# A weight ring of six slots instead of five, with the last up piece outside the down pieces

### What is the reference?

```python
def modulation(cond, w_mod, b_mod):
    m = jax.nn.silu(cond) @ w_mod + b_mod
    return m.reshape(cond.shape[0], N_SUB, 3, D_MODEL)

def swiglu(u, w_up, w_down):
    a, b = jnp.split(u @ w_up, 2, axis=-1)
    return (jax.nn.silu(a) * b) @ w_down

def trunk_layer(...):
    u = rmsnorm(x, ln_pre[0]) * (1.0 + sc) + sh
    x = x + 0.5 * gt * rmsnorm(swiglu(u, f1u, f1d), ln_post[0])
    ...
    mix_out, k, v = mixer(u, w_in, conv_w, lam_qk, subln_g, w_o, lambda_init, ctx_k, ctx_v)
    x = x + gt * rmsnorm(mix_out, ln_post[1])
    ...
    x = x + 0.5 * gt * rmsnorm(swiglu(u, f2u, f2d), ln_post[2])
```

### What does the change do?

The ring grows by 4,096 columns of bf16, 8 KB per partition, and the scratch in which GpSimd's transfers keep their descriptors is set to 8,192 bytes. Before the down pieces there are six slots; the sixth lies behind the down pieces. The first seven pieces get other slots, so that wmod 0 lands in a slot that nothing has used. The rotation starts at slot 2, by which the last up piece of the first layer, up1 10, comes into the sixth slot. The down pieces of the first layer start at column 0 instead of 5,632; behind them wq goes to the sixth slot, wk to column 5,632, wv to 9,728. The pieces share eight semaphores instead of six. The order of the pieces and of TensorE's work stays.

```diff
-    first = dict(zip(order, (0, 2, 1, 3, 4, 0, 1)))
+    first = dict(zip(order, (3, 5, 2, 0, 1, 4, 3)))
...
-    place, after, live, slot = {}, {}, [], 0
-    starts = [0, 4096, 8192, 12288, 16384]
+    place, after, live, slot = {}, {}, [], 2
+    starts = [0, 4096, 8192, 12288, 16384, 22528]
     for kind, i in order:
         if kind in ("dn1", "dn2"):
-            lo = 5632 * ((i + (1 if kind == "dn1" else 2)) % 4)
-            slot, starts = 0, [5632, 9728, 13824, 17920, 0]
+            lo = 5632 * ((i + (0 if kind == "dn1" else 2)) % 4)
+            slot, starts = 0, [22528, 5632, 9728, 13824, 17920, 0]
         elif (kind, i) in first:
             lo = starts[first[kind, i]]
         else:
-            lo, slot = starts[slot], (slot + 1) % 5
+            lo, slot = starts[slot], (slot + 1) % 6
...
-    nc = bass.Bass("TRN2", target_bir_lowering=False)
+    nc = bass.Bass("TRN2", target_bir_lowering=False, dynamic_dma_scratch_size=8192)
...
-        ring = sb("ring", [128, 22528], BF16)
+        ring = sb("ring", [128, 26624], BF16)
...
-        d_ring = [sem("d_ring%d" % i) for i in range(6)]
+        d_ring = [sem("d_ring%d" % i) for i in range(8)]
...
-                e.dma_start(out=ring[:, lo:lo + PCOLS[kind]], in_=piece_src(kind, i)).then_inc(d_ring[n % 6], 16)
+                e.dma_start(out=ring[:, lo:lo + PCOLS[kind]], in_=piece_src(kind, i)).then_inc(d_ring[n % 8], 16)
...
-                e.wait_ge(d_ring[n % 6], 16 * (n // 6 + 1))
+                e.wait_ge(d_ring[n % 8], 16 * (n // 8 + 1))
```

### What did one profiled run look like?

How to read it: one execution, slowest core, us unless ns; L and a number is a source line. 1 busy time by engine, 2 the same in 40 slices (tenths; PEclk the granted TensorE clock), 3 DMA queues, 4 the chain that set the end, 5 groups by cost and what they waited for, 6 DMA issues and landing times.

```text
span 934.0 us, 16401 instructions; the slowest of 8 cores (925.9 to 934.0 us)
## 1 busy us (share of the span) xinstructions
PE 872.3 (93%) x5862; PEld 477.8 (51%) x5862; DVE 377.4 (40%) x679; ACT 422.6 (45%) x734; POOL 40.7 (4%) x77
## 2 busy tenths in 40 slices
PE   2799999999999979999999997988999999999995
PEld 0347555555444654455555564443465555554455
DVE  0256522222115457717756473447522122111247
ACT  4043422222225656866888885776621111112332
POOL 3000000000000020000000000000000000000000
PEclk9999999999999999999999998999999999999998
DMA  9987787865801098256020229140074603540013
GB/s 186 183 191 108 130 125 123 148 111 97 132 0 45 3 155 172 80 102 125 2 46 2 47 36 156 37 78 14 0 136 92 124 13 63 102 85 1 23 68 136
DMA packets 19855, 81.17 MB, mean 87 GB/s; under 512 B 4160, under 2 KB 6592, under 8 KB 12992
## 3 DMA queue, kind: packets, MB, share of 16 engines
q0 software_dynamic: 12512, 68.23, 42.3%
q1 hardware_dynamic: 6864, 11.50, 3.4%
q10 hardware_dynamic: 400, 0.39, 0.1%
HBM read 132.60 MB, written 10.49 MB: 153 GB/s over the span
## 4 chain that ended last, share of the span: by engine, by line
PE 82%; DMA 5%; ACT 5%; DVE 4%; issue 3%; POOL 0%; DVEq 0%; ACTq 0%; POOLq 0%
PE ps L604 23%; PE ps L507 20%; PE ps L489 9%; PE ps L479 9%; PE ps L783 5%; PE ps L752 4%; DMA ring<-wmod 3%; PE ps L677 3%; PE ps L767 3%; DMA ring<-wv 2%; PE ps L436 2%; PE ps L698 1%; ACT R L1127 1%; DVE SC L1250 1%; ACT R L887 1%
## 5 line engine op out<-in xcount | busy, mean ns | idle before, releaser
L604 PE MATMUL ps<-R,ring 128*128 128x512 bf16 (+1 forms) x1248 | 230.1, 343 | 0.0
L507 PE MATMUL ps<-R,ring 128*128 128x512 bf16 (+2 forms) x1056 | 199.6, 351 | 6.3 <-DMA ring<-up 4.7
L604 PEld LDWEIGHTS ps<-R,ring 128*128 128x128 bf16 x1248 | 121.6, 98 | 103.5 <-issue 0.2
L507 PEld LDWEIGHTS ps<-R,ring 128*128 128x128 bf16 x1056 | 104.1, 99 | 95.6 <-issue 12.1
L479 PE MATMUL ps<-R,ring 128*128 128x512 bf16 (+1 forms) x528 | 107.5, 344 | 3.7 <-ACT R L887 3.5
L489 PE MATMUL ps<-R,ring 128*128 128x512 bf16 (+1 forms) x528 | 107.0, 345 | 0.0
L970 ACT ACTIVATE SC<-ps 128x512 bf16<-128x512 f32 (+1 forms) x72 | 37.7, 524 | 130.8 <-PE ps L604 124.9
L942 ACT ACTIVATE SC<-ps 128x512 f32<-128x512 f32 (+1 forms) x66 | 34.6, 525 | 129.4 <-PE ps L479 124.8
L1357 DVE TENSOR_TENSOR R<-ps,SC 128x512 bf16<-128x512 f32 (+1 forms) x66 | 39.8, 602 | 131.9 <-PE ps L489 122.6
L479 PEld LDWEIGHTS ps<-R,ring 128*128 128x128 bf16 x528 | 51.3, 98 | 48.6 <-issue 5.8
L489 PEld LDWEIGHTS ps<-R,ring 128*128 128x128 bf16 x528 | 51.8, 98 | 44.2 <-issue 1.3
(11 more groups left out here) (140 smaller groups left out, 738.0 us busy)
## 6 DMA issues: line engine op xcount, KB each, us to landing
ring<-up POOLq DMA_DIRECT2D x22, 1024.0 KB, 13.3
ring<-wmod POOLq DMA_DIRECT2D x18, 1024.0 KB, 14.9
ring<-dn POOLq DMA_DIRECT2D x8, 1408.0 KB, 11.7
yT<-xTs SPq DMA_DIRECT2D x17, 256.0 KB, 2.1
xTs<-xT POOLq DMA_DIRECT2D x4, 1024.0 KB, 27.2
ring<-wc POOLq DMA_DIRECT2D x4, 768.0 KB, 18.4
vout<-R SPq DMA_DIRECT2D x10, 256.0 KB, 3.0
kT<-R SPq DMA_DIRECT2D x8, 256.0 KB, 3.6
```

What stands on the lines that cost most here:

```text
L507: return e.matmul(bank(3 * half + q % 3, 258 if ext else NB[b]), lhsT=w[:, k, col:col + 128], rhs=uE[:, k, :] if ext else uB[b][:, k, :], ...
L604: mm = e.matmul(bank(g % 3, n), lhsT=w[:, k, col:col + 128], rhs=rhs[b][:, k, :], start=(k == 0), stop=(k == nk - 1))
```

### What were the times without the change?

| What | Value |
| --- | --- |
| Time, median of 3 | 933.5 us (932.74 to 934.3) |
| Profiled execution, its own time | 935.58 us |
| Its span on the slowest core (cores: 925.9 to 934.0) | 934.0 us |
| TensorE busy (PE) | 872.3 us, 93% |
| VectorE, ScalarE busy | 377.4 us, 422.6 us |
| GpSimd's transfers, share of 16 DMA engines | 42.3% |
| TensorE in the chain that ended last | 82% |
| DMA in that chain | 5% |
| First eight wv products after their wait, in that chain | 3.13 us, against 1.75 us for the next eight |

### What did the forecast say?

TensorE was taken to bound the kernel, busy for 93% of the span. The wv wait gave 1.9 us, the opening nothing, and the remaining effects roughly cancelled: 931.5 us, 8 in 10 between 929.3 and 934.0.

### Did it help?

Change in run time: +0.31%.

The changed kernel takes 936.36 us (median of 21 runs) against 933.57 us for the kernel before (21 runs, taken together with them). The ratio is 1.0031, with a 95% interval of 1.0021 to 1.0041; disturbed runs are left out of it.

The account below looks back on a forecast made before the run.

Parts of the forecast that it names:

- TensorE's two waits for weight pieces: TensorE's waits for up1 0 in the opening, left at 4.7 us, and for wv, 4.6 us, cut by 1.9.
- wq out of the way, wv sooner: After the down projection: wq lands long before, wk at 340.4 us, wv at 347.1 instead of 349.0, 1.9 us off.
- The slow clock behind the wait: First wv products: part of 1.4 us regained by a shorter pause, roughly cancelled by ScalarE's and VectorE's next-block work.
- the two terms: The wv wait, 1.9 us shorter, and the first wv products' gain, roughly cancelled by ScalarE's and VectorE's next-block work.
- The opening: Kernel start: first pieces delivered in unchanged order, wait for up1 0 stays 4.7 us; nothing waits for wmod 0.
- The way to slower: First eleven transfers: half the scratch makes GpSimd wait, early pieces some 3 us late, 935.5 us; chance of slower 0.11.

### Why was the prediction wrong?

**The main cause.** Weights that are issued earlier hold back the stores of v, and the attention cannot begin on VectorE until those have landed. On the slowest core of the changed kernel wmod 13 is issued between the last two v stores (409.16 us, the stores at 407.65 and 409.4), and wmod 14 joins before they are done; the last v store lands after 24.66 us, VectorE stands for 7.5 us, and TensorE for 7.9 us. With one wait added, so that wmod 13 is issued only when the stores have landed, the changed kernel takes 930.15 us instead of 936.36. With the old places, the new scratch and ring, and only wmod 13 moved early, it takes 939.20 us, against 933.45 without that move.

**Which waits the change touches.** The forecast, 931.5 us, took TensorE's two waits for weight pieces as the only places where the change could act. This is the step that failed. The change reached a third wait, which had no cost before: VectorE's for the v stores, 7.5 us on the slowest core after. On core 1 before, the last store was issued about 414.2 us and landed within 15.8 us, by about 430.0, and the copy that needs it started at 432.3: some 2 us to spare. It landed in a gap between two weight pieces: 111 store packets went through in the microsecond from 428 us. After, an earlier piece fills that time, and the gap comes one piece later. The slack was in the trace of before, but a view of waits lists only what already waits. The prediction followed the pieces up to wv and did not ask what the pieces behind it would run beside.

**wq out of the way, wv sooner.** The forecast had wq land long before, wk issued one group later and wv landing one piece behind wk, 1.9 us sooner counted from its issue. The mechanism was right and its size too small. On the slowest core wk took 10.1 us, not 11.5, and wv 14.74 us from issue to landing instead of 17.66, so 2.9 us. Over the eight cores wv took 15.4 to 18.2 us before and 12.8 to 15.4 after; with the old places and the new resources (scratch, ring and semaphores) it took 14.6 to 17.3, so it is mostly the places that shorten it. TensorE's wait for wv fell from 2.4 to 4.7 us on the eight cores to at most 2.4, with no wait on three of them. Not all of this is the places': with the old ones and the new resources three cores had no wait either, and the longest was 4.3 us.

**The slow clock behind the wait.** On core 1 the first eight wv products took 3.45 us before, with the granted clock at 0.72 from 350 to 355 us, and 1.89 after at 1.00: 1.56 us gained. The forecast let this gain cancel against losses on ScalarE and VectorE in the next block, and on this core it did: the next wait for ScalarE's u stayed 2.7 us long, and the nine products behind it took 3.78 us instead of 2.12, with a granted clock of 0.87 and 0.79 in the stretches around them where it had been 1.00. That is 1.66 us lost. So of the two terms only wv's was mis-sized. With the store's wait gone the change brings 3.8 us, where the forecast had 2.0 (933.5 - 931.5); 1.0 us of the difference is wv's (2.9 - 1.9), and the rest is not traced to a step.

**The opening.** The forecast left it as it was. The wait for up1 0 did stay (4.7 us before, 5.1 after), but the second run of up products starts at 35.7 to 36.8 us on the eight cores before and at 34.2 to 35.9 after. The new places are not what brings this, as with the old places and the new resources it is 34.6 to 35.6 on the eight cores as well; that kernel's time is 933.45 us against 933.95, no difference that shows. Three further kernels with the new resources start it at 34.1 to 35.6, but of the kernel before there is one profiled execution, so whether it comes from the resources or from one execution to the next is open.

**The way to slower.** It named half the descriptor scratch and a time of 935.5 us. The time came out near that, at 936.36, but this was luck, as the reason was wrong: with the smaller scratch, the larger ring and the old places the kernel takes 933.45 us, ratio 0.9992 (0.9983 to 1.0002). Nor does GpSimd wait for room: in the changed kernel it issues its first twelve transfers back to back, the last at 9.05 us.

### What carries over to other kernels?

A prefetch that nothing waits for still takes its share of the DMA engines: before you free a slot, list the stores and loads that are under way at the new time of issue, and how long before their need they land now. A store that must land before a buffer is used again is as much on the path as a load; hold the unhurried weights behind it, as a single wait on the stores did here, worth 6.2 us (936.36 to 930.15). When slots are added, keep the order in time of what has slack and let only the piece that was late move; no run here tried that by itself.

### What did the runs show of the hardware?

Beside queued weights a store advanced by the count of packets and not by bytes: 64 beside 64 in 4 us with weight packets of 8.1 KB (0.06 MB against 0.52), and 301 in 4 us once only 49 weight packets ran beside it. By these counts larger packets of the weights make the store slower; no run varied their size alone.

The wait has a step in it. With wmod 14 held back until the stores had landed, the larger backlog alone held the copies by up to 2.8 us. Without that, two of the eight cores in the profiled execution waited 7.5 and 7.7 us. On both, the stores moved quickly in the gap behind wmod 13 (88 packets in the microsecond from 427 us on core 1, 76 in the one from 423 us on core 5), but 38 and 27 packets were left when the weights came again, and these took some 6 to 7 us more. On core 2, with a wait of 1.3 us, 13 packets were left. The metric is the slowest core, so such a wait is paid even if few cores have it. Why cores 1 and 5 had more packets left than others with the same schedule is open.
